# Attention values moved ahead of the next unit's transpose in TensorE's order, in a two-layer hybrid trunk

### What is the reference?

```python
def sliding_attention(q, k, v, q_gain, k_gain, sinks, bias):
    q = rms_norm(q, q_gain)
    k = rms_norm(k, k_gain)
...
    logits = jnp.einsum('bcqgrd,bckgd->bgrcqk', qc, kb,
                        preferred_element_type=jnp.float32) * (A_HEAD_DIM ** -0.5)
...
    mx = jnp.maximum(jnp.max(logits, axis=-1, keepdims=True), sink)
    p = jnp.exp(logits - mx)
    probs = p / (jnp.sum(p, axis=-1, keepdims=True) + jnp.exp(sink - mx))
    out = jnp.einsum('bgrcqk,bckgd->bcqgrd', probs.astype(v.dtype), vb)
    return out.reshape(bsz, s, A_HEADS * A_HEAD_DIM)
```

### What was edited?

In TensorE's order behind a tile, the values of unit u-2 are issued before the turn of unit u-1 and no longer after it. No instruction is added or removed, and the other engines' orders stay as they were.

```diff
                     u = n - FIRST_R
                     if 0 <= u < UNITS:
                         logits(u)
+                    if 2 <= u < UNITS + 2:
+                        values(u - 2)
                     if 1 <= u < UNITS + 1:
                         turn(u - 1)
-                    if 2 <= u < UNITS + 2:
-                        values(u - 2)
                     if n in RET_AT:
                         ret_step(*RET_AT[n])
```

### Where does the old version spend its time?

One profiled execution on the slowest core, in us unless ns is written; L12 is line 12 of the kernel. 1 busy time (PEld: TensorE's weight loads), 2 busy tenths in 40 slices (PEclk: granted clock), 3 DMA queues, 4 the chain that ended last, 5 costly groups with the idle time before them and its releaser, 6 DMA issues. The chain is left out here.

```text
span 2226.8 us, 47735 instructions
## 1 busy us (share of the span) xinstructions
PE 1947.2 (87%) x18402; PEld 1354.2 (61%) x18403; DVE 887.9 (40%) x2055; ACT 651.0 (29%) x1249; POOL 235.1 (11%) x445
## 2 busy tenths in 40 slices
PE   6999999999897987896589999999997998967873
PEld 4777677788754554553367776777886555534441
DVE  4685565445421211121348755844454221211112
ACT  3346654233211110111234466432322111111110
POOL 2000000000011211121300000000000222211122
PEclk9999999999998998998789999999999999988996
DMA  8522122224699999999822221121355999999994
GB/s 278 201 82 76 38 77 76 76 76 153 270 388 423 421 424 422 421 424 420 305 67 76 77 76 65 69 95 57 133 224 206 395 422 425 422 420 424 422 420 156
DMA packets 130408, 540.12 MB, mean 243 GB/s; under 512 B 20672, under 2 KB 22912, under 8 KB 110704
## 3 DMA queue, kind: packets, MB, share of 16 engines
q1 hardware_dynamic: 110624, 497.06, 55.6%
q0 software_dynamic: 19456, 41.77, 5.6%
q10 hardware_dynamic: 240, 0.09, 0.0%
HBM read 512.92 MB, written 28.05 MB: 243 GB/s over the span
## 5 line engine op out<-in xcount | busy, mean ns | idle before, releaser
L860 PE MATMUL bank<-hT_r,ring_r 128*128 128x512 f32 x1632 | 534.9, 401 | 12.1 <-DVE ring_r L1275 7.5
L860 PEld LDWEIGHTS bank<-hT_r,ring_r 128*128 128x128 f32 x1632 | 310.2, 190 | 94.4 <-issue 28.6
L860 PE MATMUL bank<-X_r,ring_r 128*128 128x512 f32 x816 | 321.0, 393 | 0.0
L641 POOL DMA_DIRECT2D results_by_slot<-work x384 | 190.7, 497 | 894.3 <-ACT work L1173 839.4
L1509 DVE TENSOR_TENSOR PT<-PT,bank 128x128 f32<-128x128 f32 x96 | 27.6, 288 | 600.8 <-ACT PT L1169 600.8
L1275 DVE TENSOR_TENSOR ring_r<-ring,ring_r 128x1024 fp32r<-128x1024 f32 x166 | 201.7, 1222 | 133.4 <-ACT ring_r L1025 130.0
L905 PE MATMUL bank<-hn,PT 128*32 128x256 f32 x3136 | 192.8, 385 | 3.5 <-DVE PT L1473 3.5
L1025 ACT ACTIVATE ring_r<-ring 128x1024 fp32r<-128x1024 f32 x166 | 172.8, 1052 | 56.5 <-PE bank L860 35.4
L946 PE MATMUL bank<-mix,S 128*32 128x256 f32 x2176 | 140.0, 414 | 42.0 <-DMA mix<-in_w_up 41.9
L860 PEld LDWEIGHTS bank<-X_r,ring_r 128*128 128x128 f32 x816 | 155.3, 190 | 34.1 <-issue 3.6
L946 PE MATMUL bank<-ring,S 128*32 128x256 f32 x1984 | 126.4, 412 | 42.8 <-DMA ring<-in_w_up 37.9
(11 more groups left out here) (196 smaller groups left out, 2497.6 us busy)
## 6 DMA issues: line engine op xcount, KB each, us to landing
ring<-in_w_in SPq DMA_DIRECT2D x28, 2048.0 KB, 8.2
ring<-in_w_up SPq DMA_DIRECT2D x22, 2048.0 KB, 29.4
ring<-in_w_gate SPq DMA_DIRECT2D x22, 2048.0 KB, 26.9
ring<-in_w_down SPq DMA_DIRECT2D x22, 2048.0 KB, 32.2
mix<-in_w_down SPq DMA_DIRECT2D x22, 2048.0 KB, 32.9
down<-in_w_down SPq DMA_DIRECT2D x20, 2048.0 KB, 32.1
mix<-in_w_up SPq DMA_DIRECT2D x20, 2048.0 KB, 30.9
mix<-in_w_gate SPq DMA_DIRECT2D x20, 2048.0 KB, 26.9
```

The source lines that it names most:

```text
L641: pl.dma_start(ybuf[bass.ds(g * BLK, BLK), 256 * h:256 * (h + 1)], yrow[p][BLK * h:BLK * (h + 1), :]).then_inc(y_out[p], 16)
L860: ins = pe.matmul(ps[:, :], stationary, moving, start=first and j == 0, stop=last and j == 2)
```

### How fast was the old version?

| what | value |
| --- | --- |
| median of 3 runs | 2226.32 us (2225.49 to 2229.21) |
| profiled execution, time | 2228.41 us |
| profiled execution, span | 2226.8 us |
| mean granted TensorE clock | 0.946 of full speed |
| busy in the span | PE 87%, PEld 61%, DVE 40%, ACT 29%, POOL 11% |

### What was predicted before the run?

TensorE was taken to set the pace where the change acts, at 6.80 us a step. From 2226.3 us, less 11.2 for neighbouring shapes, less 2 for filled waits, plus 1 for VectorE: 2214 us, range 2208 to 2221.

### What happened to the run time?

Run time stayed within half a per cent, down by 0.3%.

The changed kernel took 2220.64 us in the median of 6 runs (2217.88 to 2223.83), the kernel before 2228.62 us beside it (6 runs, 2225.49 to 2230.26). The ratio is 0.997, 95% interval 0.996 to 0.9979: 0.3% of 2228.62 us, some 6.7 us faster (4.7 to 8.9), where the two medians themselves differ by 8.0 us. The forecast of 2214 us meant 12.3 us against 2226.3 us, so between half and two thirds of it came.

What follows compares the result with a forecast made beforehand.

Steps and rivals of the forecast that it cites:

- the 0.18 us that the prediction took: Full steps behind a tile: logits, values, turn take 0.96 us in place of 1.14; over 62 steps 11.2 us gained.
- The values fill waits at the turns: TensorE's waits for VectorE at the turns, 7.3 us in all: values fill up to 0.39 us each, about 2 us gained.
- faster steps, which leave VectorE less time: Steps where VectorE is behind: faster steps leave it less time, put at 1 us lost.
- ScalarE's lateness: Later turn delays ScalarE's copy to PT; VectorE's scaling misses next turn, 62 steps lose 0.2 us net: 2239 us; slower 0.03.

### Why was the prediction right in its direction and wrong in its size?

**What made the kernel faster.** Moving the values ahead of the turn puts the turn, which uses the whole 128x128 array, directly ahead of the next tile, which does too. Before, a turn lasted 0.37 us until the values (128x64) started; now the tile starts 0.19 us after the turn. The full step, from one unit's logits to the next, went from 6.80 to 6.62 us, exactly the 0.18 us that the prediction took from the one step that already had a turn next to a tile. That holds in about 58 of the 62 steps of both layers that have a turn and values (all but two in each layer, told below): 10.4 us. It is the main cause of the measured gain. The Trainium skill, in TensorEngine Tiling (Array Packing), section "Key Properties", says that a change of tiling mode, not of the tile alone, drains the engine. The traces fit that, with 0.37 us from a turn to the values and 0.19 us to a matmul of the turn's own shape; the drain itself no run here shows. With the turn moved to the other side, directly behind a tile, the step fell to 6.66 us as well, though the values came no earlier, so most of the gain of the plain step, 0.14 of 0.18 us, is had from the neighbours' shapes alone. That kernel lost more at its waits and to the clock behind them (2231.2 us against 2226.8).

**The values fill waits at the turns: right.** About 2 us were forecast. The steps whose turn waited went from 8.21 to 7.62 us, 0.4 beyond the 0.18; with the smaller cases this gives 1.3 us a layer, 2.6 in all.

**The step that failed: that faster steps, which leave VectorE less time, cost 1 us in all.** No row stood behind that 1 us, and it was too small twice over. First, the later turn makes ScalarE's copy of the turned probabilities later by 0.38 us. In one step of each layer ScalarE passes that on without a gap to the square root and so to the work of VectorE that releases the first scores of retention head 1. TensorE comes to these scores 0.36 us sooner, so its wait for them grows from 3.4 to 4.1 us: what the step ahead gains is lost in this one, and as much again. A turn five steps on waits longer too (1.5 us, before 1.0), and its step takes 0.3 us more than before. With the clock held, these two steps lose 2.1 us over two layers. The prediction had named ScalarE's lateness, but for every step and as the way to a slower kernel; it acted in one chain a layer.

Second, and not in the forecast at all: TensorE's clock. Behind the 4.1 us of idle time the granted clock was 0.50 (1.2 GHz), and the scores and the start of the tile ran at it for 5 us, in 4 of 4 cases. Behind the 3.4 us of before that happened in 2 of 4. Each fall costs 2.3 to 2.6 us, so in the second layer, as first traced, 0.7 us of extra waiting came to cost some 3 us, since there the clock now fell and had not before. The Trainium skill, in TensorE: Matmul & The Clock Gate, part 1, section "What's actually happening", says that the throttled state is the default and that activity releases it; the traces agree, with 0.50 granted behind the idle wait and 1.00 again after 5 us of work.

Put together: the forecast was 11.2 us from the neighbours and 2 from filled waits, less 1. The traces show 10.4 and 2.6, less 2.1 for the two steps and less some 2.5 for the clock, which fell twice in each execution of the changed kernel that was traced and once in each of the kernel before. So the term put at 1 us came to 4.6, and 8.4 us of gain are left; the mixers, from a layer's first logits to its first expert matmul, became 8.6 us shorter (1002.6 to 994.0 us).

**How far this is shown.** With the wait filled by three matmuls that compute nothing used, and the wait's end not moved, the clock stayed at 1.00, and the changed order took 2214.14 us against 2225.69 us for the old order with the same fill: 11.55 us, near the 12.3 that was forecast, where the two without the fill differed by 6.5 us on the same chip. The traces say how much of that lies in the mixers: they shrink by 8.6 us without the fill and by 10.9 with it (1000.6 to 989.7). So 2.3 us of the missing gain are the clock by the traces.

The remaining 2 us between 8.6 and 6.5 were found in no stage; the time outside the mixers is the same in both kernels within its own scatter (1224 to 1226 us). In the comparison that gave the result, the medians differed by 8.0 us, and its interval (4.7 to 8.9 us) holds 8.6. One way to the rest was not tested: if the clock falls less often in the kernel before than the one time per execution in its two traces, the change loses more to it, up to two falls or some 5 us. That the fill gave the old order only 1.1 us, less than half the price of one fall, points that way. That part stays open, and so does what decides whether the clock falls: behind the same 3.4 us it did and did not.

### What carries over to other kernels?

In a chain of small matmuls between large ones, group by array shape: a piece with the shape of its neighbour is cheap, and the price is read from any step of the trace where the two already stand together. Then follow what the moved piece releases: here a turn 0.38 us later held up an engine that had no slack in one step, and its end stood under TensorE's longest wait in the attention steps. Such a wait can be dearer than its length, since the work behind it may run at half the clock: in the attention steps the clock fell behind unfilled waits of 1.9 to 4.1 us in 10 of 14 cases, over all orders traced, and at 4.1 us in each of four. Three matmuls on constants, ended before the wait does, kept the clock up in all four waits that they filled, and took the changed kernel from 2220.3 to 2214.1 us.

### What was not expected of the hardware?

The same binary met the same wait of 3.4 us twice in an execution, and the clock fell behind it once: in the first layer in one trace (14.51 against 11.98 us for the step), in the second in the other (14.54 against 11.99). Behind the 4.1 us of the changed kernel it fell in all four cases. The length of the wait alone does not tell: with the turn put ahead of the logits it fell behind two of four waits of 1.9 us too. And where matmuls that compute nothing stood in the wait, with 0.1 to 0.5 us of idle time ahead of them and 0.4 to 0.8 us behind, the clock stayed full in all four cases.
